# An expert layer's weighted sum of V rows: from diagonal matmuls on TensorE to VectorE, with one 8 KB row per expert

## The chip, the core and the metric
The kernel runs on one core of a Trainium2 chip. A core has a matrix engine (TensorE, PE in the profile; PEld is its weight load), VectorE (DVE), ScalarE (ACT), GpSimd (POOL), a queue engine (SyncE, SP) and 16 DMA engines that move data between HBM and the on-chip memories SBUF and PSUM. Each engine runs its own list of instructions; they meet at semaphores. The metric is the device time of one launch in microseconds, lower is better.

## The reference
One encoder block over 1024 tokens of width 1024 in float32: windowed attention and a pooling mixer, merged, then a layer of single-neuron experts, which is what this case is about. For each token and each of 8 heads, the 16 best of 16384 experts are found by product keys; each expert has a row u and a row v of 1024 numbers.
```python
scores = jnp.einsum('bshpc,hpnc->bshpn', q, sub_keys).astype(jnp.float32)
top_s, top_i = lax.top_k(scores, PEER_TOPK)
cand_s = (top_s[..., 0, :, None] + top_s[..., 1, None, :]).reshape(...)
best_s, best_pos = lax.top_k(cand_s, PEER_TOPK)
gate = jax.nn.softmax(best_s, axis=-1)
u_e = jnp.take(u_table, ic, axis=0)
act = jax.nn.gelu(jnp.einsum('thkd,td->thk', u_e, xc), approximate=False) * gc
v_e = jnp.take(v_table, ic, axis=0)
return jnp.einsum('thk,thkd->td', act, v_e)
```
So each token gathers 128 u rows and 128 v rows of 4 KB: 1.07 GB in all.

## The kernel before
Tokens are worked in 8 tiles of 128 (a token per partition). A first stage projects (lines 234 to 402), a second mixes, adds and routes the first chunk (lines 643 to 920), and a third, from line 970 on, gathers the experts' rows and sums. The third is written for each engine apart; the order on each engine is that of the code, and the semaphores tie them.

**Routing.** A chunk is two heads (CH = 2, four chunks a tile). `search` (line 468) takes the top 16 of each key set with Max8, FindIndex8 and MatchReplace8 on VectorE, `choose` (line 474) combines two sets to 256 candidates, takes their top 16 and computes the row numbers `chosen`. TensorE makes the scores (line 554), ScalarE copies them out of PSUM (line 534). In the third stage the routing of the chunk after runs beside a chunk's heads: `search` behind the first head, `choose` behind the second (`experts_with_route`, line 949).

**A head.** GpSimd copies the row numbers (line 988) and issues 16 indirect DMAs for u rows, then 16 for v rows (line 995); each fetches one row for each of 128 tokens, 512 KB, into one of 8 slots of `u_rows` or of `v_rows`. It waits for the slot first: `u_used` for a u slot, given back by the dot, `v_used` for a v slot, given back by a matmul. VectorE takes the dot of each u row with the normed token (line 1036, an instruction and its accumulator read). ScalarE applies gelu to the 16 dots of the head (line 1087), VectorE multiplies by the gate (`coef`, line 1047), and ScalarE builds for each rank a 128x128 diagonal matrix of `coef` (line 1091, four buffers). TensorE multiplies it with the v row, two matmuls of 512 columns, and adds up all 128 of a tile in two PSUM banks, `acc` (line 1120).

**A tile's end.** VectorE does the first eight dots of the tile that follows (`begin`, line 1025), waits for the last matmul, adds the residual (x2, line 1059), ScalarE takes the sum of squares and its root (lines 1099, 1101), VectorE scales (y, line 1064) and SyncE stores (line 978). The tiles are a loop on each engine, the last one outside it.

## Time and profile before
| | us |
|---|---|
| median of 3 runs | 4024.06 |
| least and most of the runs | 4023.6, 4029.91 |
| span of the profiled execution | 4027.4 |
| busy: TensorE, VectorE, ScalarE, GpSimd | 2988.9, 1962.9, 786.2, 2212.9 |

The span is the time from the first to the last instruction of the one execution that was traced; it is 0.1% over the median of the runs, so next to nothing lies around it. A share of busy time is a mean over three stages that differ, so the table of stretches is read for the third stage by itself. In the time line a row has a start, a length, the engine, the source line, the operation and, in brackets, how long the engine had been idle and what ended that; "issue" there means that the engine waited for nothing that the trace shows. A dot appears as a custom instruction, with its accumulator read behind it. The lengths of neighbours on VectorE overlap a little, so the distance from start to start is what counts. A busy GpSimd instruction of line 995 is the making of a DMA's descriptors and not the transfer.

### The profile page before, as it was taken

The page shows a single profiled execution, that of the slowest core. Times are in us where ns is not written, and L with a number is a line of the kernel's source. Part 1 is how long each engine was busy: PE and PEld are TensorE (multiplying, and loading weights), DVE is VectorE, ACT ScalarE, POOL GpSimd, SP SyncE. Part 2 cuts the span into 40 slices and gives each one's busy share as a digit, 9 for nine tenths or more (in the row PEclk, how much of TensorE's full clock was granted, in tenths as well). Part 3 has the DMA queues.
Part 4 walks back from the last instruction along what each step waited for, and adds up shares of the span by engine and source line. Part 5 has one row for each costly group of instructions (what it writes and reads, how often), then busy time and mean ns, then how long its engine had stood idle before and what let it go on. Part 6 is the DMA issues. An engine that isn't in the chain of part 4 may idle for free.

```text
span 4027.4 us, 32912 instructions
## 1 busy us (share of the span) xinstructions
PE 2988.9 (74%) x7656; PEld 1397.8 (35%) x7656; DVE 1962.9 (49%) x4434; ACT 786.2 (20%) x1718; POOL 2212.9 (55%) x2170
## 2 busy tenths in 40 slices
PE   8999999966667667667667676677677767776766
PEld 4444655522233233233323332333233323333322
DVE  0111333245655555555555555555555555555553
ACT  1111222211212121212121212121212121222111
POOL 0000000046666766666766766766666666677665
PEclk9999899988888888888888888888888888888887
DMA  5122523269999999899989998999999999999997
GB/s 204 44 86 99 213 102 102 88 223 350 358 346 330 347 341 340 317 351 350 338 323 347 326 349 324 338 343 349 332 346 349 351 328 348 339 349 334 351 351 289
DMA packets 329423, 1177.79 MB, mean 292 GB/s; under 512 B 35648, under 2 KB 43456, under 8 KB 324992
## 3 DMA queue, kind: packets, MB, share of 16 engines
q0 software_dynamic: 299152, 1091.44, 74.1%
q1 hardware_dynamic: 30192, 85.56, 5.9%
q14 instruction: 62, 0.51, 0.0%
q8 instruction: 17, 0.28, 0.0%
HBM read 1154.05 MB, written 22.81 MB: 292 GB/s over the span
## 4 chain that ended last, share of the span: by engine, by line
issue 34%; POOL 21%; DMA 10%; PE 9%; DVE 3%; POOLq 1%; ACT 1%; ACTq 0%; DVEq 0%
POOL region L995 21%; DMA region<-in_peer_u,rowid 10%; PE bank L1120 9%; DVE region L1036 2%; ACT diag L1091 1%; POOLq L993 1%; POOLq L56 1%; POOL rowid L988 0%; DVE coef L1047 0%; DVE x L1059 0%; PE bank L567 0%; ACT y L1099 0%; ACT gelu L1087 0%; DVE dots L1036 0%; DVE weight L1021 0%
## 5 line engine op out<-in xcount | busy, mean ns | idle before, releaser
L1120 PE MATMUL bank<-region,diag 128*128 128x512 f32 x4096 | 1909.2, 629 | 872.5 <-ACT diag L1091 872.5
L1036 DVE CUSTOM_DVE_ANT_0 region<-region,h_now 128x1024 f32<-128x1024 f32 x1024 | 1251.5, 1226 | 1288.3 <-DMA region<-in_peer_u,rowid 1237.3
L1120 PEld LDWEIGHTS bank<-region,diag 128*128 128x128 f32 x4096 | 825.0, 203 | 1936.9 <-issue 1661.3
L995 POOL DMA_INDIRECT region<-in_peer_v,rowid x1024 | 1052.1, 1027 | 634.1 <-PE bank L1120 450.2
L995 POOL DMA_INDIRECT region<-in_peer_u,rowid x1024 | 1117.9, 1092 | 350.3 <-issue 292.2
L1091 ACT ACTIVATE diag<-ident,coef 128x128 f32<-128x128 f32 x1024 | 390.1, 399 | 1172.8 <-PE bank L1120 1141.7
L375 PE MATMUL bank<-region,hT 128*128 128x512 f32 (+1 forms) x896 | 362.3, 565 | 9.3 <-ACT hT L313 5.8
L567 PE MATMUL bank<-region 128*128 128x512 f32 x512 | 242.5, 629 | 67.6 <-DVE x L1059 53.2
L688 POOL DMA_DIRECT2D x_scratch<-x x8 | 4.3, 534 | 460.9 <-DVE x L907 460.9
L375 PEld LDWEIGHTS bank<-region,hT 128*128 128x128 f32 x896 | 169.6, 191 | 191.7 <-issue 181.0
L1087 ACT ACTIVATE gelu<-dots 128x16 f32<-128x16 f32 x64 | 13.8, 216 | 914.1 <-DVE dots L1036 914.1
L567 PEld LDWEIGHTS bank<-region 128*128 128x128 f32 x512 | 102.2, 203 | 200.6 <-issue 191.7
L545 ACT ACTIVATE region<-bank 128x512 f32<-128x512 f32 x96 | 57.3, 597 | 351.3 <-PE bank L567 284.3
L274 POOL DMA_DIRECT2D gate_scratch<-region x7 | 3.8, 539 | 210.6 <-ACT region L307 210.6
L782 PE MATMUL bank<-region,mT 128*128 128x512 f32 x256 | 112.0, 595 | 6.8 <-ACT mT L825 6.8
L765 PE MATMUL bank<-region 128*128 128x512 f32 x256 | 113.2, 600 | 3.2 <-DVE gates_in L896 2.6
L364 DVE TENSOR_TENSOR region<-bank,region 128x512 f32<-128x512 f32 x32 | 21.9, 691 | 154.8 <-PE bank L375 154.8
L1036 DVE DVE_READ_ACCUMULATOR2_ANT dots<- 128x1 f32 x1024 | 84.7, 83 | 0.0
L355 DVE COPY u_sb<-bank 128x512 f32<-128x512 f32 x8 | 5.5, 692 | 154.5 <-PE bank L375 154.5
L782 PEld LDWEIGHTS bank<-region,mT 128*128 128x128 f32 x256 | 48.0, 190 | 66.0 <-issue 64.0
L765 PEld LDWEIGHTS bank<-region 128*128 128x128 f32 x256 | 48.5, 192 | 62.2 <-issue 58.0
L907 DVE TENSOR_TENSOR x<-bank,xres 128x512 f32<-128x512 f32 x16 | 11.0, 691 | 103.0 <-PE bank L782 103.0
(124 smaller groups left out, 1599.2 us busy)
## 6 DMA issues: line engine op xcount, KB each, us to landing
region<-in_peer_u,rowid POOLq DMA_INDIRECT x1024, 6.2
region<-in_peer_v,rowid POOLq DMA_INDIRECT x1024, 5.9
region<-in_bias_table SPq DMA_DIRECT2D x8, 1538.0 KB, 8.2
region<-in_w_gate SPq DMA_DIRECT2D x4, 2048.0 KB, 21.8
gates_in<-gate_scratch SPq DMA_DIRECT2D x8, 1024.0 KB, 5.9
region<-in_w_query SPq DMA_DIRECT2D x1, 8192.0 KB, 28.1
gate_scratch<-region POOLq DMA_DIRECT2D x7, 1024.0 KB, 4.1
region<-u_scratch SPq DMA_DIRECT2D x8, 768.0 KB, 9.5
```

The costliest lines, as they stand in the source:

```text
L56: engine.sem_inc(passed, 1)
L364: nc.vector.tensor_tensor(gates[:, part], bank[:, :], bg[:, part], ALU.add).then_inc(by_dve.free, 1)
L375: last = nc.tensor.matmul(bank[:, 0:n], hT[:, k, :], w[:, k, :], start=(k == 0), stop=(k == KC - 1))
L545: nc.scalar.activation(to, bank[:, :], ACT.Copy).then_inc(ring.free, 1)
L567: last = nc.tensor.matmul(bank[:, :], h2T[:, k * P:(k + 1) * P], wq_sb[:, k, c * BANK:(c + 1) * BANK], start=(k == 0), stop=(k == KC - 1))
L765: last = nc.tensor.matmul(bank[:, :], of[:, k, :], wb_sb[:, b, k, c * BANK:(c + 1) * BANK], start=(k == 0), stop=(k == AC - 1))
L782: last = nc.tensor.matmul(bank[:, :], mT[:, k, :], wo_sb[:, k, c * BANK:(c + 1) * BANK], start=(k == 0), stop=(k == KC - 1))
L993: pool.wait_ge(used, g * TOPK + j + 1)
L995: pool.indirect_dma_start(ring_rows[:, slot, :], None, table[:, :], bass.IndirectOffsetOnAxis(rowid[:, s, j:j + 1], 0)).then_inc(arrived[s ...
L1036: nc.vector.tensor_tensor_reduce(out=u_rows[:, slot, :], in0=u_rows[:, slot, :], in1=h2_now, scale=1.0, scalar=0.0, op0=ALU.mult, op1=ALU.add,
L1091: nc.scalar.activation(diag[:, j % DIAGS, :], ident[:, :], ACT.Copy, scale=coef[:, s, j:j + 1]).then_inc(diag_ready, 1)
L1120: last = nc.tensor.matmul(acc[c][:, :], diag[:, j % DIAGS, :], v_rows[:, slot, c * BANK:(c + 1) * BANK], start=(hd == 0 and j == 0), stop= ...
```

## The change
The two tables are laid side by side, so a row is u and v of one expert, 8 KB. GpSimd issues one indirect DMA of 1 MB for each rank into a ring of eight slots of 8 KB per partition (the same memory as the two rings before). A slot is given back when its v half has been added. The diagonals and their matmuls are gone: `acc` is a tile in SBUF, and VectorE adds coef times the v half with one `scalar_tensor_tensor` a row (`add_pair`), each waiting for the one before. Work goes by pairs of ranks: two dots, then the two adds of the pair before. ScalarE makes `coef` for each pair: a gelu of two columns and two copies scaled by the gate. The routing is cut into steps, which stand between the pairs, on VectorE in `route_first` and `route_second`. The gates have two buffers (`weight`, with `weight_free`), and `normalise` of chunk 0 runs at the end of the second stage.
```diff
-                  w_out, norm2_g, w_query, sub_keys_t, peer_u, peer_v, norm_final_g,
+                  w_out, norm2_g, w_query, sub_keys_t, peer_uv, norm_final_g,
...
-        weight = keep("weight", [P, CK])
+        weight = keep("weight", [P, 2, CK])
...
+            def top16(k, sets, values, to, to_index, done):
+                for i in range(sets):
+                    if k == 0:
+                        last = nc.vector.max(to[:, i, 0:8], values[:, i, :])
+                    elif k == 1:
+                        last = nc.vector.max_index(to_index[:, i, 0:8], to[:, i, 0:8], values[:, i, :])
...
+            def search(t, c, k):
+
+                if k == 0:
+                    topk.begin(t * CHUNKS + c)
+                    ring.emptied(dve, t, 3 * c + SCORE)
+                else:
+                    topk.wait(dve)
+                top16(k, CS, scores, top, topi, topk.add if k < 4 else lambda last: last.then_inc(scores_used, 1))
+
...
+            def choose(t, c, k):
...
+            def normalise(t, c):
...
+                dve.wait_ge(weight_free, chunk + 1)
+                nc.vector.tensor_tensor(weight[:, c % 2, :].rearrange("p (h k) -> p h k", h=CH), per_head,
...
+                    dve.sem_inc(weight_free, 2)
+                    normalise(0, 0)
...
-        u_rows, v_rows = (take(RING * D).rearrange("p (s n) -> p s n", s=RING) for _ in range(2))
+        rows_uv = take(RING * 2 * D).rearrange("p (s n) -> p s n", s=RING)
...
-        DIAGS = 4
-        diag = keep("diag", [P, DIAGS, P])
+        PAIRS = TOPK // 2
+        acc = keep("acc", [P, D])[:, :]
...
+        rows_in = [sem(f"rows_in{i}") for i in range(RING)]
+        rows_used, dots_ready = sem("rows_used"), sem("dots_ready")
+        ids_ready, gelu_ready, coef_ready = (sem(n) for n in ("ids_ready", "gelu_ready", "coef_ready"))
...
-        acc = psum[4:6]
...
+        def chunk_after(t, hd, last):
+            ahead, c = divmod(hd // CH + 1, CHUNKS)
+            return None if last and ahead else (t + ahead, c)
...
-                    for table, ring_rows, arrived, used in ((peer_u, u_rows, u_in, u_used), (peer_v, v_rows, v_in, v_used)):
-                        for j in range(TOPK):
-                            slot = j % RING
-                            pool.wait_ge(used, g * TOPK + j + 1)
-                            settle(pool, passed)
-                            pool.indirect_dma_start(ring_rows[:, slot, :], None, table[:, :],
-                                                    bass.IndirectOffsetOnAxis(rowid[:, s, j:j + 1], 0)
-                                                    ).then_inc(arrived[slot], 16)
+                    for j in range(TOPK):
+                        slot = j % RING
+                        pool.wait_ge(rows_used, g * TOPK + j + 1)
+                        settle(pool, passed)
+                        pool.indirect_dma_start(rows_uv[:, slot, :], None, peer_uv[:, :],
+                                                bass.IndirectOffsetOnAxis(rowid[:, s, j:j + 1], 0)
+                                                ).then_inc(rows_in[slot], 16)
...
+                    dot_pair(t * PEER_HEADS, 0, 0)
...
+                def dot_pair(g, s, p):
+                    for j in (2 * p, 2 * p + 1):
                         slot = j % RING
-                        dve.wait_ge(u_in[slot], slot_value(g, j))
-                        nc.vector.tensor_tensor_reduce(out=u_rows[:, slot, :], in0=u_rows[:, slot, :], in1=h2_now,
+                        dve.wait_ge(rows_in[slot], slot_value(g, j))
+                        row = rows_uv[:, slot, 0:D]
+                        nc.vector.tensor_tensor_reduce(out=row, in0=row, in1=h2_now,
                                                        scale=1.0, scalar=0.0, op0=ALU.mult, op1=ALU.add,
-                                                       accum_out=dots[:, s, j:j + 1]).then_inc(u_used, 1)
-
-                def step(t, hd, route):
-                    g, s = t * PEER_HEADS + hd, hd % 2
-                    dot(g, s, range(0 if hd else RING, TOPK))
-                    if s == 0:
-                        normalise(t, hd // CH)
-                        dve.wait_ge(weight_ready, t * CHUNKS + hd // CH + 1)
-                    dve.wait_ge(gelu_ready, g + 1)
-                    nc.vector.tensor_tensor(coef[:, s, :], gelu[:, s, :], weight[:, s * TOPK:(s + 1) * TOPK], ALU.mult
-                                            ).then_inc(coef_ready, 1)
-                    route()
+                                                       accum_out=dots[:, s, j:j + 1]).then_inc(dots_ready, 1)
+
+                def add_pair(g, s, p, first=False):
+                    dve.wait_ge(coef_ready, g * TOPK + 2 * p + 2)
+                    for j in (2 * p, 2 * p + 1):
+                        row = rows_uv[:, j % RING, D:2 * D]
+                        by = coef[:, s, j:j + 1]
+                        dve.wait_ge(rows_used, RING + g * TOPK + j)
+                        if first and j == 0:
+                            nc.vector.tensor_scalar(acc, row, by, None, ALU.mult).then_inc(rows_used, 1)
+                        else:
+                            nc.vector.scalar_tensor_tensor(out=acc, in0=row, scalar=by, in1=acc,
+                                                           op0=ALU.mult, op1=ALU.add).then_inc(rows_used, 1)
+
+                def route_first(of, p):
+                    if p == 3:
+                        search(*of, 0)
+                    elif p == 4:
+                        search(*of, 1)
+                        search(*of, 2)
+                    elif p == 5:
+                        search(*of, 3)
+                        search(*of, 4)
+                    elif p == 6:
+                        choose(*of, 0)
+                        choose(*of, 1)
+                    elif p == 7:
+                        choose(*of, 2)
+                        choose(*of, 3)
+
+                def route_second(of, p):
+                    if p == 0:
+                        choose(*of, 4)
+                        choose(*of, 5)
+                    elif p == 1:
+                        choose(*of, 6)
+                        choose(*of, 7)
+                        choose(*of, 8)
+                    elif p == 2:
+                        choose(*of, 9)
+                    elif p == 3:
+                        choose(*of, 10)
+                        choose(*of, 11)
+                    elif p == 5:
+                        normalise(*of)
 
                 def end(t, last):
-                    if not last:
-                        begin(t + 1)
-                    dve.wait_ge(v_used, RING + HK * (t + 1))
+                    dve.wait_ge(rows_used, RING + HK * (t + 1))
                     dve.wait_ge(x1_copied, t + 1)
                     dve.wait_ge(rstd_ready, t + 1)
-                    for c in range(2):
-                        part = slice(c * BANK, (c + 1) * BANK)
-                        nc.vector.tensor_tensor(x2[:, part], acc[c][:, :], x1_now[:, part], ALU.add).then_inc(x2_ready, 1)
+                    nc.vector.tensor_tensor(x2, acc, x1_now, ALU.add).then_inc(x2_ready, 2)
                     dve.wait_ge(rms_ready, t + 1)
...
+                def tile(t, last):
+                    for hd in range(PEER_HEADS):
+                        of = chunk_after(t, hd, last)
+                        g = t * PEER_HEADS + hd
+                        for p in range(PAIRS):
+                            if hd or p:
+                                dot_pair(g, hd % 2, p)
+                            if p:
+                                add_pair(g, hd % 2, p - 1, first=hd == 0)
+                            elif hd:
+                                add_pair(g - 1, (hd - 1) % 2, PAIRS - 1)
+                            if of and hd % CH == 0:
+                                route_first(of, p)
+                            elif of:
+                                route_second(of, p)
+                            if hd == PEER_HEADS - CH - 1 and p == 6 and not last:
+                                norm(t + 1)
+                    if not last:
+                        begin(t + 1)
+                    add_pair(t * PEER_HEADS + PEER_HEADS - 1, (PEER_HEADS - 1) % 2, PAIRS - 1)
+                    end(t, last)
...
+                def coefficients(t, hd, p):
                     g, s = t * PEER_HEADS + hd, hd % 2
-                    if s == 0:
-                        route()
-                    act.wait_ge(u_used, RING + TOPK * (g + 1))
-                    nc.scalar.activation(gelu[:, s, :], dots[:, s, :], ACT.Gelu).then_inc(gelu_ready, 1)
-                    act.wait_ge(coef_ready, g + 1)
-                    for j in range(TOPK):
-                        act.wait_ge(v_used, g * TOPK + j + 1 + RING - DIAGS)
-                        nc.scalar.activation(diag[:, j % DIAGS, :], ident[:, :], ACT.Copy, scale=coef[:, s, j:j + 1]
-                                             ).then_inc(diag_ready, 1)
-                    if s == 1:
-                        route()
+                    pair = slice(2 * p, 2 * p + 2)
+                    act.wait_ge(dots_ready, g * TOPK + 2 * p + 2)
+                    nc.scalar.activation(gelu[:, s, pair], dots[:, s, pair], ACT.Gelu).then_inc(gelu_ready, 1)
+                    act.wait_ge(gelu_ready, g * PAIRS + p + 1)
+                    for j in (2 * p, 2 * p + 1):
+                        nc.scalar.activation(coef[:, s, j:j + 1], gelu[:, s, j:j + 1], ACT.Copy,
+                                             scale=weight[:, hd // CH % 2, s * TOPK + j:s * TOPK + j + 1]
+                                             ).then_inc(coef_ready, 1)
...
+                def tile(t, last):
+                    start(t)
+                    for hd in range(PEER_HEADS):
+                        of = chunk_after(t, hd, last)
+                        if hd == PEER_HEADS - CH - 1 and not last:
+                            measure(t + 1)
+                        if hd % CH == 0:
+                            act.wait_ge(weight_ready, t * CHUNKS + hd // CH + 1)
+                        if of and hd % CH == 0 and of[1] == 0:
+                            turned(of[0])
+                        for p in range(PAIRS):
+                            coefficients(t, hd, p)
+                            if of and hd % CH == 0 and 1 <= p <= 3:
+                                search(*of, p - 1)
+                            if of and hd % CH == 1 and p == 2:
+                                choose(*of)
+                        if hd % CH == 1:
+                            act.wait_ge(coef_ready, (t * PEER_HEADS + hd + 1) * TOPK)
+                            act.sem_inc(weight_free, 1)
+                    end(t, last)
...
+                def tile(t, last):
+                    for hd in range(0, PEER_HEADS, CH):
+                        of = chunk_after(t, hd, last)
+                        if of and of[1] == 0:
+                            turn_h2(of[0])
+                        if of:
+                            for use in (QUERY, QUERYT, SCORE):
+                                search(*of, use)
...
-        "peer_u": a["peer_u"][0], "peer_v": a["peer_v"][0], "norm_final_g": a["norm_final_g"],
+        "peer_uv": np.concatenate([a["peer_u"][0], a["peer_v"][0]], axis=1), "norm_final_g": a["norm_final_g"],
```
On VectorE, in the middle of a tile at a chunk's first head, before: `in7` is the last slot of the ring, the rows with only `dots` are accumulator reads, `coef` is the gate's product, and the whole of `choose` follows in one piece.
```order
L1036 ISA dots 128x1
L1036 ISA region,dots<-region,h_now 128x1024 [waits u_rows_in7]
L1036 ISA dots 128x1
L1046 REGISTER_ALU
L1047 TENSOR_TENSOR coef<-gelu,weight 128x16 [waits gelu_ready]
L477 REGISTER_ALU
L479 CAST topf<-topi 128x64 [waits scores_used]
L480 TENSOR_TENSOR region<-top 128x512
L51 REGISTER_ALU
L462 MAX best<-region 128x8 [waits topk_steps]
```
The same engine now, sixth pair of a chunk's first head: `acc` is the sum, `coef_ready` comes from ScalarE, `rows_used` is counted by the adds themselves.
```order
L1035 ISA region,dots<-region,h_now 128x1024 [waits rows_in4]
L1035 ISA dots 128x1
L1035 ISA region,dots<-region,h_now 128x1024 [waits rows_in5]
L1035 ISA dots 128x1
L1044 REGISTER_ALU [waits coef_ready]
L1048 SCALAR_TENSOR_TENSOR acc<-region,coef,acc 128x1024 [waits rows_used]
L1044 REGISTER_ALU
L1048 SCALAR_TENSOR_TENSOR acc<-region,coef,acc 128x1024 [waits rows_used]
L481 REGISTER_ALU
L482 CAST topf<-topi 128x64 [waits scores_used]
L483 TENSOR_TENSOR region<-top 128x512
```
Two adds stand behind every two dots, and a piece of the routing (here the start of `choose`) behind the adds, where all of `choose` stood behind sixteen dots.

On GpSimd, the end of one head and the start of the next, before: `u_rows_used` is counted by dots and `v_rows_used` by matmuls.
```order
L995 DMA region<-in_peer_u,rowid 128x1024 [waits u_rows_used]
L995 DMA region<-in_peer_v,rowid 128x1024 [waits v_rows_used] x16
L988 ISA
L988 COPY rowid<-region 128x16
L989 REGISTER_ALU
L993 REGISTER_ALU [waits ids_ready]
L995 DMA region<-in_peer_u,rowid 128x1024 [waits u_rows_used]
```
Now:
```order
L1006 DMA region<-in_peer_uv,rowid 128x2048 [waits rows_used]
L1000 ISA
L1000 COPY rowid<-region 128x16
L1001 REGISTER_ALU
L1004 REGISTER_ALU [waits ids_ready]
L1006 DMA region<-in_peer_uv,rowid 128x2048 [waits rows_used]
```
The sixteen v rows are gone, each of the sixteen DMAs left has 2048 columns, and all wait for `rows_used`, which the adds count.

## Rows read from the trace of the kernel before
**Rows 1.** Stretch table, experts' stage: length, busy per engine, clock, DMA share, GB/s
```profile
846.00:4025.00 3179.00, 2196.58 (x5009) 970.46 (x5007) 1774.38 (x4090) 619.06 (x1369) 2178.10 (x2107) 0.84 0.93 340
```

**Rows 2.** Time line of GpSimd: start, length, instruction, idle before and its releaser
```profile
2887.32 0.94 POOL L995 DMA_INDIRECT region<-in_peer_u,rowid  x1 [0.30 <-issue]
...
2925.58 0.94 POOL L995 DMA_INDIRECT region<-in_peer_v,rowid  x1 [0.78 <-PE bank L1120]
```

**Rows 3.** Wait list from 1000 us on: who waited for whom, total, times, longest
```profile
POOL region L995 <- PE bank L1120: 427.6, 428, 6.4
```

**Rows 4.** Page, costliest groups: busy, mean ns, idle before, releaser
```profile
L1120 PE MATMUL bank<-region,diag 128*128 128x512 f32 x4096 | 1909.2, 629 | 872.5 <-ACT diag L1091 872.5
...
L995 POOL DMA_INDIRECT region<-in_peer_v,rowid x1024 | 1052.1, 1027 | 634.1 <-PE bank L1120 450.2
...
L995 POOL DMA_INDIRECT region<-in_peer_u,rowid x1024 | 1117.9, 1092 | 350.3 <-issue 292.2
...
L1091 ACT ACTIVATE diag<-ident,coef 128x128 f32<-128x128 f32 x1024 | 390.1, 399 | 1172.8 <-PE bank L1120 1141.7
```

**Rows 5.** Time line, dots end to end beside GpSimd's issues
```profile
2459.20 1.22 DVE L1036 CUSTOM_DVE_ANT_0 region<-region,h_now 128x1024 f32<-128x1024 f32 x1
...
2459.24 1.99 POOL L995 DMA_INDIRECT region<-in_peer_v,rowid  x1 [0.30 <-issue]
...
2460.34 1.22 DVE L1036 CUSTOM_DVE_ANT_0 region<-region,h_now 128x1024 f32<-128x1024 f32 x1
...
2461.53 1.99 POOL L995 DMA_INDIRECT region<-in_peer_v,rowid  x1 [0.30 <-issue]
```

**Rows 6.** Groups by form, VectorE, experts' stage: the scaled sum of the output
```profile
L1064 DVE SCALAR_TENSOR_TENSOR y<-x,small,final_gain 128x1024 f32<-128x1024 f32 x8 | 10.3, 1285 | 0.3
```

**Rows 7.** Time line and a group of VectorE: dependent and independent neighbours
```profile
2317.81 1.22 DVE L498 TENSOR_TENSOR region<-half_f,iota_sb 128x1024 f32<-128x1024 f32 x1
...
2319.07 1.29 DVE L504 TENSOR_TENSOR region<-region,topf 128x512 f32<-128x512 f32 x2
...
2321.90 0.17 DVE L518 RECIPROCAL small<-small 128x1 f32<-128x1 f32 x1
...
2322.10 1.28 DVE L520 SCALAR_TENSOR_TENSOR region<-region,small,gain 128x1024 f32<-128x1024 f32 x1
...
549.87 1.13 DVE L863 SCALAR_TENSOR_TENSOR region<-bank,region 128x128 f32<-128x128 f32 x4
...
L863 DVE SCALAR_TENSOR_TENSOR region<-bank,region 128x128 f32<-128x128 f32 x32 | 9.0, 344 | 0.9 <-PE bank L708 0.9
```

**Rows 8.** Stretch table: one search, one choose, one normalise
```profile
2467.04:2472.80 5.76, 5.16 (x8) 2.29 (x9) 5.17 (x32) 1.68 (x5) 0.60 (x1) 0.64 0.46 183
...
2311.44:2321.98 10.54, 9.81 (x17) 4.32 (x18) 9.47 (x29) 2.48 (x7) 7.21 (x8) 0.71 0.98 359
...
2466.07:2466.68 0.61, 0.00 (x0) 0.00 (x0) 0.54 (x5) 0.22 (x1) 0.00 (x0) 0.50 1.03 410
```

**Rows 9.** Time line of VectorE: first dot, a tile's end, the last output
```profile
838.33 0.69 DVE L1028 COPY h_now<-region 128x1024 f32<-128x1024 f32 x1 [5.21 <-PEq L643]
...
845.64 1.23 DVE L1036 CUSTOM_DVE_ANT_0 region<-region,h_now 128x1024 f32<-128x1024 f32 x1 [6.61 <-DMA region<-in_peer_u,rowid]
...
2450.18 0.16 DVE L1061 RECIPROCAL small<-small 128x1 f32<-128x1 f32 x1 [2.82 <-ACT small L1101]
...
2456.90 1.23 DVE L1036 CUSTOM_DVE_ANT_0 region<-region,h_now 128x1024 f32<-128x1024 f32 x1 [5.23 <-issue]
...
4023.06 1.28 DVE L1064 SCALAR_TENSOR_TENSOR y<-x,small,final_gain 128x1024 f32<-128x1024 f32 x1
```

**Rows 10.** Stretch table: 8 us with full DMA engines
```profile
2908.00:2916.00 8.00, 2.46 (x3) 1.18 (x4) 6.95 (x19) 1.49 (x5) 5.97 (x6) 0.50 1.00 366
...
2948.00:2956.00 8.00, 4.33 (x18) 2.15 (x16) 6.75 (x11) 3.07 (x4) 6.20 (x6) 0.99 1.00 395
```

**Rows 11.** Line 995: time from issue to landing
```profile
DMA to landing us min/median/max: 4.1/6.1/10.5
```

275 lines of the change are left out of this document (118 added, 157 removed).

## The prediction
> **What bounds the kernel now.** I read the table of stretches first, then the groups of instructions, the waits and the time line of GpSimd. The experts' stage, from the first dot at 845.6 us to the end, is 3179 of the span's 4027.4 us [rows 1]: eight tiles of 128 gathered pairs of rows, about 397 us each. The change is there and almost nowhere else. In that stage the DMA engines are busy 93% of the time at 340 GB/s, TensorE 69%, GpSimd 69%, VectorE 56% [rows 1]. The reader is tempted to call it bound by DMA. The time line of GpSimd says otherwise: a typical u row is issued 0.30 + 0.94 = 1.24 us behind the one before, and the 0.30 is GpSimd's own, no wait; the last 8 v rows of a head come 0.78 + 0.94 = 1.72 us apart, each released by a matmul of TensorE [rows 2]. So the pace is that of GpSimd's 2048 issues and of TensorE giving v slots back, for which GpSimd waits 428 us [rows 3]. VectorE, the engine that gets the added work, is free for 44% of the stage.
>
> **What the change removes.** 4096 matmuls of 0.629 us (1909 us of TensorE), 1024 diagonals of 0.40 us on ScalarE, and 1024 of the 2048 indirect DMAs, 1.03 and 1.09 us of GpSimd in the mean [rows 4]. With them goes the wait of GpSimd for TensorE. None of these engines stands on the new path: GpSimd's issues become 1024 x (0.30 + 1.0 to 2.0) = 1330 to 2360 us, TensorE keeps only the routing's matmuls, and ScalarE does a gelu of two columns and two copies of one for each pair of rows: at no more than a diagonal's 0.40 us each, 1.2 us in a pair's 5 us.
>
> **What it adds to VectorE, and the sum.** For each pair of rows VectorE now runs dot, dot, add, add. I work with the distance from start to start, not with durations.
> - A dot behind a dot starts 1.146 us later although it lasts 1.22: the last 0.08 us overlap [rows 5].
> - The add is a scalar_tensor_tensor of 128x1024 with all operands in SBUF. That form stands in the trace: 1285 ns [rows 6]. The two adds of a pair are a chain through acc, so the second waits for the first to end. Such a wait on the own engine costs some 0.04 us: the instruction at 2317.81 of 1.22 us is followed at 2319.07, and 2321.90 + 0.17 at 2322.10 [rows 7]. What follows the second add is independent of it; four instructions of the same op with 128 columns, 344 ns each, fill 1.13 us, so they start 0.26 apart, 0.08 under their duration [rows 7]. The second add thus costs 1.205.
> - A pair: 2 x 1.146 + 1.285 + 0.04 + 1.205 = 4.82 us; 512 pairs: 2468 us. Bounds: with nothing overlapped and 0.10 us for the handover (the mean of the routing's waits, below) 2 x 1.23 + 2 x 1.285 + 0.10 = 5.13, 2627 us in all; with every add at 1.205, 4.70, 2406 us. I take 4.82, since all its terms are read from the nearest forms.
> - The routing of the chunk after (search, choose, normalise) stays, cut into ten pieces between the pairs. One chunk of it fills 5.76 + 10.54 + 0.61 = 16.9 us, of which VectorE is busy 15.2; the other 1.7 are some 17 waits for its own results, 0.10 each [rows 8]. Between 15.2 and 16.9, then; about half of the waits fall away, as a piece begins long after the one before: 16.1. 31 chunks: 499 us.
> - A tile's end: x2 in one instruction 1.22 (two SBUF inputs of 1024 columns, as at 2317.81 [rows 7]), the wait for ScalarE's square root 2.82, reciprocal 0.16 + 0.04, y 1.285: 5.5 us, eight times, 44. Between tiles: norm 0.17 + 1.28 [rows 7], the copy of h2 0.69, and 5.23 us after the loop's branch, in which VectorE waits for nothing that the trace shows [rows 9]: 7.4 us, seven times, 52.
> Together 2468 + 499 + 44 + 52 = 3063 us. Ahead of it 845.6 us as before, and 1.3 us because the first transfer is twice as long; behind it 3 us of the last store, as now (4027.4 less 4023.06 + 1.28) [rows 9]. That is 3913 if no row is ever late.
>
> **What late rows add.** A row is now 1 MB. At a DMA share of 0.99 to 1.00 the trace shows 366 to 395 GB/s [rows 10], so 2.65 to 2.87 us a row, 5.3 to 5.7 a pair, against VectorE's 4.82 without routing and 4.82 + 1.0 on average with it. So DMA has 1 to 9% to spare over a chunk, but not in each stretch: seven of the sixteen pairs of a chunk have no piece of routing or a short one. There VectorE asks for 34.3 us of work while DMA needs 37 to 40; the 3 to 6 us come out of rows that landed ahead while the pieces ran. How far ahead is set by the ring: eight slots, and a slot is free only when its add is done, a pair after its dot. Bounds: 0, and 2 us in each of 32 chunks, 64 us. At the start the ring is empty, some 8 us more. I take 24 + 8: 3945 us.
>
> Edits at nothing: coef on ScalarE (a pair of lead, above; without it every pair would wait about 1 us, 500 us); routing on TensorE, which is not waited for in other chunks than a tile's first; normalise of chunk 0 ahead of the barrier, hidden behind the store of x1 that GpSimd waits for; the first add of a tile without accumulation, -0.6 us a tile.
>
> GpSimd's issue is where a busier VectorE bites. In [rows 5] VectorE runs dots end to end and GpSimd's issues grow from 0.94 to 1.99 us: each starts just behind a dot's start and ends 0.89 us after the next dot's start, while the dots keep their 1.146. The price is up to one VectorE instruction for each issue, 0.30 + 1.29 + 0.89 = 2.5 us against 3.0 us that VectorE needs for a row: hidden. The Trainium skill, "SBUF — State Buffer", section "Who interferes with whom", says that a VectorE instruction with two SBUF inputs and a GpSimd instruction that reads SBUF lock each other out, whoever starts first holding the port for its whole instruction. The trace agrees for GpSimd and not for VectorE. Taken word for word, the rule would also have VectorE wait for whole GpSimd instructions, and that is a rival below.
>
> **The rivals.**
> 1. The ring comes round too slowly (slower). From a pair's first dot to the release of its second slot are 4.82 + a piece of 1.0 + 2.29 + 2.6 = 10.7 us; then 0.78 until GpSimd is there, up to 2.0 for its issue, and the landing. Now an issue takes 4.1, 6.1 or 10.5 us to land (least, median, longest, issue included) [rows 11]; with the issue's 0.94 off and twice the bytes (+1.4) that is 4.6, 6.6 or 11. The loop over four pairs is 17, 19 or 23.4 us, the 1.1 taken off by which the second dot starts later; VectorE needs 4 x 5.8 = 23.3. It decides once landing takes over 11 us after the issue; at 13 us four pairs take 25.4 us, 128 x 25.4 + 96 + 850 = 4197. Against it: the median is far from it.
> 2. The DMA engines bound it. If rows of 8 KB came no faster than today's 340 GB/s, a row takes 3.08 us: 1024 x 3.08 = 3158 plus 850 is 4008, and with the ends of tiles half uncovered 4050. For it: a share of 0.93; against it: 395 GB/s in 8 us, and GpSimd's pace of 1.25 us a row.
> 3. The joints of the chain of adds cost the upper bound, 5.13 a pair: 3945 + 159 = 4104. For it: no row here has dot and add in turn.
> 4. VectorE is held by GpSimd: 1024 issues of 0.94 us, half of it met: +480, 4425. Against it: dots 1.146 apart across three issues [rows 5]. It is the Trainium skill's rule of above, word for word.
>
> **How the numbers follow.** About 0.2% (8 us) is what a measurement here can tell from no change. Forecast 0.63 (3885 to 4015, all faster); rival 1 0.14 (slower; its mild form 4040 to 4100); rival 2 0.13 (a third each way); rival 3 0.07 (partly same, else slower); rival 4 0.03. Faster: 0.63 + 0.05 of rival 2 + 0.02 of rival 3 = 0.70; same 0.05 + 0.03 of the same two; slower the rest, 0.22. The span's 4027.4 is 0.1% over the median of 4024.06, which I leave out. The range to leave two in ten out is 3885 to 4080.
>
> **What would show it.** VectorE busy 93 to 97% of the stage from 847 us and pairs 4.8 us apart where no piece stands; adds of 1285 ns; waits of VectorE for rows under 70 us; TensorE busy under 350 us in the stage; DMA share near 0.88; GpSimd issues mostly 1.0 to 2.2 us. Wrong, if VectorE waits for rows over 100 us (rivals 1 and 2: told apart by whether the DMA share is under or over 0.95), or if adds or dots lie further apart than 1.32 with no wait named (3, 4).

## The result

The changed kernel took 3886.91 us (median of 4 runs, 3884.28 to 3889.69) against 4026.98 for the kernel before: a ratio of 0.9647, 95% interval 0.9634 to 0.9661. The forecast was 3945, with 3885 to 4080 as its range. The direction was right and the gain, 140 us, is 1.8 times the one forecast: the median lies 2 us inside the range's lower end, and 0.9647 of the 4024.06 us that the forecast started from is 3882, 3 us outside it. The profiled execution has a span of 3882.3 us; the account below is made against that.

The experts' stage after, in the table of stretches (length, busy us of TensorE, its weight load, VectorE, ScalarE and GpSimd with their instructions, granted clock, DMA share, GB/s); it answers to [rows 1]:
```profile
846.00:3885.00 3039.00, 353.14 (x908) 186.25 (x908) 2920.71 (x5037) 562.96 (x1823) 1376.58 (x1081) 0.55 0.93 355
```
VectorE is busy 2921 of 3039 us, 96%, where it was 56%; TensorE fell from 2197 to 353. The DMA share is 0.93 as before, at 355 GB/s in place of 340: the same share says nothing on whether the rows set the pace, as the first experiment shows.

The costliest groups of the page after (busy us, mean ns, idle before, and by whom it ended), answering to [rows 4]:
```profile
L1006 POOL DMA_INDIRECT region<-in_peer_uv,rowid x1024 | 1362.6, 1331 | 1638.0 <-DVE acc L1048 1341.8
L1048 DVE SCALAR_TENSOR_TENSOR acc<-region,coef,acc 128x1024 f32<-128x1024 f32 x1016 | 1302.6, 1282 | 18.3
L1035 DVE CUSTOM_DVE_ANT_0 region<-region,h_now 128x1024 f32<-128x1024 f32 x1024 | 1212.3, 1219 | 43.3 <-issue 26.8
```
1024 issues in place of 2048, of 1.33 us in the mean; GpSimd now waits 1342 us for adds. An add lasts 1282 ns, where 1285 was read from [rows 6].

The time line of VectorE in a pair without routing (start, length, instruction), answering to [rows 5]:
```profile
2844.61 1.22 DVE L1035 CUSTOM_DVE_ANT_0 region<-region,h_now 128x1024 f32<-128x1024 f32 x1
...
2845.76 1.22 DVE L1035 CUSTOM_DVE_ANT_0 region<-region,h_now 128x1024 f32<-128x1024 f32 x1
...
2846.90 2.60 DVE L1048 SCALAR_TENSOR_TENSOR acc<-region,coef,acc 128x1024 f32<-128x1024 f32 x2
2849.42 1.22 DVE L1035 CUSTOM_DVE_ANT_0 region<-region,h_now 128x1024 f32<-128x1024 f32 x1
```
And GpSimd beside it:
```profile
2844.18 1.32 POOL L1006 DMA_INDIRECT region<-in_peer_uv,rowid  x1 [2.34 <-DVE acc L1048]
2845.81 1.98 POOL L1006 DMA_INDIRECT region<-in_peer_uv,rowid  x1 [0.30 <-issue]
2848.99 1.32 POOL L1006 DMA_INDIRECT region<-in_peer_uv,rowid  x1 [1.20 <-DVE acc L1048]
```
Dot, dot, two adds, next dot: 1.15 + 1.14 + 2.52 = 4.81 us; the forecast had 4.82. The issue at 2845.81 starts inside a dot and takes 1.98 us, and the dot and adds beside it are as long as elsewhere.

What VectorE waited for from 846 us on (total us, times, longest):
```profile
DVE region L1035 <- issue: 26.8, 6, 5.4
DVE small L1089 <- ACT small L1148: 22.6, 8, 2.8
DVE region L1035 <- DMA region<-in_peer_uv,rowid: 5.4, 7, 1.2
DVE region L513 <- DVE found L511: 4.7, 28, 0.2
DVE acc L1046 <- ACT coef L1139: 3.1, 3, 1.8
```
Rows are waited for 5.4 us in this list; the rest is the branch between tiles, the square root, and small change. VectorE's own instructions are the time.

### The profile page after: what moved, and what is told of

Read it like the earlier page. It is cut to its first block, busy times and chain, and to the rows that moved or that the text cites. A ratio compares the mean times of both kernels' runs of the same rounds, so it can differ in the third digit from the quotient of the medians.

```text
span 3882.3 us, 23322 instructions
## 1 busy us (share of the span) xinstructions
PE 1146.0 (30%) x3560; PEld 613.2 (16%) x3560; DVE 3110.6 (80%) x5386; ACT 731.4 (19%) x2173; POOL 1413.4 (36%) x1146
## 4 chain that ended last, share of the span: by engine, by line
DVE 52%; issue 22%; DMA 3%; DVEq 1%; ACT 1%; POOL 0%; POOLq 0%; ACTq 0%
DVE region L1035 22%; DVE acc L1048 18%; DMA region<-in_peer_uv,rowid 3%; DVE region L461 1%; DVE found L511 1%; DVE topi L459 1%; DVE topi L465 1%; DVE pos L459 1%; DVE top L463 1%; DVE dots L1035 1%; DVE region L506 1%; DVE top L457 1%; DVE best L463 1%; DVE pos L465 0%; DVE region L483 0%
## 5 line engine op out<-in xcount | busy, mean ns | idle before, releaser
L1006 POOL DMA_INDIRECT region<-in_peer_uv,rowid x1024 | 1362.6, 1331 | 1638.0 <-DVE acc L1048 1341.8
L1048 DVE SCALAR_TENSOR_TENSOR acc<-region,coef,acc 128x1024 f32<-128x1024 f32 x1016 | 1302.6, 1282 | 18.3
L1035 DVE CUSTOM_DVE_ANT_0 region<-region,h_now 128x1024 f32<-128x1024 f32 x1024 | 1212.3, 1219 | 43.3 <-issue 26.8
L595 PE MATMUL bank<-ident,region 128*128 128x128 f32 x128 | 31.9, 397 | 1880.7 <-ACT region L562 1880.7
L1136 ACT ACTIVATE gelu<-dots 128x2 f32<-128x2 f32 x512 | 104.3, 204 | 2353.6 <-DVE dots L1035 2353.5
L595 PEld LDWEIGHTS bank<-ident,region 128*128 128x128 f32 x128 | 20.6, 198 | 1907.0 <-ACT region L562 1907.0
L590 PE MATMUL bank<-region 128*128 128x512 f32 x512 | 268.7, 685 | 24.8 <-ACT region L554 16.4
L1139 ACT ACTIVATE coef<-gelu,weight 128x1 f32<-128x1 f32 x1024 | 246.1, 287 | 16.7
L577 PE MATMUL bank<-ident,region 128*128 128x128 f32 x64 | 14.8, 407 | 516.6 <-DVE region L537 516.6
L590 PEld LDWEIGHTS bank<-region 128*128 128x128 f32 x512 | 113.0, 228 | 162.3 <-issue 162.3
L784 PE MATMUL bank<-region 128*128 128x512 f32 x256 | 113.2, 600 | 3.3 <-DVE gates_in L919 2.7
L577 PEld LDWEIGHTS bank<-ident,region 128*128 128x128 f32 x64 | 11.9, 212 | 519.2 <-issue 519.2
L600 PE MATMUL bank<-region 128*128 128x128 f32 x256 | 61.4, 415 | 105.9 <-ACT region L562 105.9
```

The costliest lines, as they stand in the source:

```text
L590: last = nc.tensor.matmul(bank[:, :], h2T[:, k * P:(k + 1) * P], wq_sb[:, k, c * BANK:(c + 1) * BANK], start=(k == 0), stop=(k == KC - 1))
L600: last = nc.tensor.matmul(bank[:, i * P:(i + 1) * P], qT[:, i, :], sk_sb[:, c * CS + i, :], start=True, stop=True)
L784: last = nc.tensor.matmul(bank[:, :], of[:, k, :], wb_sb[:, b, k, c * BANK:(c + 1) * BANK], start=(k == 0), stop=(k == AC - 1))
L1006: pool.indirect_dma_start(rows_uv[:, slot, :], None, peer_uv[:, :], bass.IndirectOffsetOnAxis(rowid[:, s, j:j + 1], 0)).then_inc(rows_in[s ...
L1035: nc.vector.tensor_tensor_reduce(out=row, in0=row, in1=h2_now, scale=1.0, scalar=0.0, op0=ALU.mult, op1=ALU.add, accum_out=dots[:, s, j:j ...
L1048: nc.vector.scalar_tensor_tensor(out=acc, in0=row, scalar=by, in1=acc, op0=ALU.mult, op1=ALU.add).then_inc(rows_used, 1)
```

## The experiments

Theory V: VectorE's instructions set the pace and rows only just keep up. Theory D: the DMA engines, at 0.93, already do. A time of one run carries no interval. "After" is the changed kernel, 3886.9 us; the kernel before, run again beside the experiments, took 4027.5 to 4031.8 us, so differences of a few us between sittings are not read. The edits are shown shortened.

### What bounds the changed kernel

**e1, thin adds.**
```diff
-   scalar_tensor_tensor(out=acc, in0=row, scalar=by, in1=acc,
+   scalar_tensor_tensor(out=acc[:, 0:64], in0=row[:, 0:64], scalar=by, in1=acc[:, 0:64],
```


> Edit: of the changed kernel, every add but a tile's first works on 64 of its 1024 columns; so 960 columns of the weighted sum are left out. Everything else, the rows fetched above all, stays. Theory V (VectorE's own instructions set the pace, rows only just keep up): about 1.0 us is taken from each of 1016 adds; the time falls until the rows themselves set it. The last chunk of the changed kernel, which has no routing, lands a row each 2.55 us, so 1024 x 2.55 = 2611, with 844 ahead and some 40 for tile ends 3495 us; 3450 to 3560. Theory D (the DMA engines, at a share of 0.93 in the stage, already set the pace): no change, 3870 to 3890 us.

Measured: 3489.63 us (one run). Its experts' stage in the table of stretches:
```profile
846.00:3487.00 2641.00, 362.05 (x911) 191.96 (x909) 1965.77 (x5039) 562.67 (x1823) 1191.56 (x1082) 0.56 0.99 409
```
The kernel leaves out 960 of the sum's 1024 columns and fetches every row. 397 us less than after, so D falls. A row takes 2641 / 1024 = 2.58 us at 409 GB/s and a share of 0.99: that is the pace of the rows alone, and the changed kernel stands 397 us above it, with a share of 0.93.

The Trainium skill, "DMA: Bandwidth & Descriptors", section "Where 436 GB/s comes from", gives about 358 GB/s as one core's half of what an HBM stack has, and says that between HBM and SBUF the HBM side binds. Read as a bound for this kernel's one core, the changed kernel's 355 would look like it. 409 GB/s over a whole stage in e1 say that it is none here.

**e6, adds of 896 columns.** The same edit with 896 in place of 64.

> Edit: of the changed kernel, every add but a tile's first works on 896 of 1024 columns; so 128 columns of the weighted sum are left out. Theory V: 0.13 to 0.16 us less for each of 1016 adds, 135 to 160 us, nearly all of it seen since the rows alone need only 3490 us: 3750, 3725 to 3790. Theory D (DMA engines set the pace): 3875 to 3890. A bound that lies between: over 3800.

Measured: 3772.66 us (one run), 114 us less. Add and rows there, first from the groups by form, then from VectorE's wait list:
```profile
L1048 DVE SCALAR_TENSOR_TENSOR acc<-region,coef,acc 128x896 f32<-128x896 f32 x1016 | 1167.4, 1149 | 18.2
```
```profile
DVE region L1035 <- DMA region<-in_peer_uv,rowid: 34.4, 67, 7.8
```
1282 - 1149 = 133 ns by 1016 adds are 135 us; 114 of them are seen. The missing 21 lie behind the dots: from each dot's start to that of the next instruction it is 1206.8 us in all, 1185.3 in the changed kernel; the wait for rows is 34.4 us in place of 5.4. V holds, and shows where it ends: rows begin to be late as soon as VectorE gets lighter.

**e3, dots and adds alternate.**
```diff
-   dot_pair(g, hd % 2, p)         # dot, dot
-   add_pair(g, hd % 2, p - 1)     # add, add
+   for i in range(2):             # dot, add, dot, add
+       dot_row(g, hd % 2, 2 * p + i)
+       add_row(g, hd % 2, 2 * p - 2 + i)
```


> Edit: in each pair dot, add, dot, add in place of dot, dot, add, add; nothing else. In the changed kernel the second add stands 1.316 us behind the first, other neighbours 1.146 and 1.202. Theory V: the joint of 0.114 us goes 504 times, 57 us at most; where rows are only just in time (slack of the second dot 0.02 to 0.3 us in the first four pairs of a chunk) some is given back: 3835 us, 3825 to 3865. Theory D: 3875 to 3890.

Measured: 3833.43 us, 0.9514 of before (0.9478 to 0.955), 53 us under after. VectorE's time line there:
```profile
2846.19 1.21 DVE L1034 CUSTOM_DVE_ANT_0 region<-region,h_now 128x1024 f32<-128x1024 f32 x1
...
2847.33 1.28 DVE L1050 SCALAR_TENSOR_TENSOR acc<-region,coef,acc 128x1024 f32<-128x1024 f32 x1
2848.53 1.22 DVE L1034 CUSTOM_DVE_ANT_0 region<-region,h_now 128x1024 f32<-128x1024 f32 x1
...
2849.67 1.28 DVE L1050 SCALAR_TENSOR_TENSOR acc<-region,coef,acc 128x1024 f32<-128x1024 f32 x1
2850.87 0.86 DVE L463 MAX8 top<-region 128x8 f32<-128x128 f32 x4
```
Both adds are now followed after 1.20 us; the pair takes 4.68. So the joint between two chained adds (1.316 us from start to start in the changed kernel, against 1.202 where a dot follows) cost 0.11 us a pair. Over 504 such joints that is 57 us, and 53 of them went over into the time.

### Which part of the change brought the gain

**e2, the sum back on TensorE, with 8 KB rows.** ScalarE's diagonals and TensorE's matmuls of the kernel before, in the new frame:
```diff
-   add_pair(...)                                           # VectorE
+   activation(diag[:, j % DIAGS, :], ident, Copy, scale=coef[:, s, j:j + 1])   # ScalarE, behind coef
+   for c in range(2):                                      # TensorE, gives the slot back
+       matmul(acc[c], diag[:, j % DIAGS, :], rows_uv[:, j % RING, D + c * BANK:D + (c + 1) * BANK])
+   AHEAD = 3                                               # pairs of dots ahead of a tile's end
```


> Edit: 8 KB rows, the ring, the routing in pieces and coef by pairs stay; the weighted sum goes back to TensorE (ScalarE makes a diagonal for each row, TensorE two matmuls of 512 columns into PSUM, and the matmul gives the slot back); the six first dots of a tile run ahead of the end of the tile before, since the sum ends later than the dots. Theory V: VectorE needs only 2 x 1.15 + 1.0 = 3.3 us a pair, TensorE 4 x 0.629 + 0.7 = 3.2, ScalarE 1.6; so rows set the pace at 2.55 us each: 3495 us, 3460 to 3600, far under the changed kernel. The gain then is that of the 8 KB rows, and the move of the sum to VectorE costs. Theory D: 3870 to 3890, as the DMA engines have nothing left. A third way, that diagonals and matmuls give slots back too late (rival 1 in another form): over 3700.

Measured: 3595.00 us, 0.8923 of before (0.8888 to 0.8958): 292 us faster than after, at the slow end of what was expected. The expectation counted half of TensorE's work: a pair has eight matmuls in the trace, which the time line shows as 3.60 us; the mechanism it gives stands without it. Since the matmuls end later than the dots, this form also runs six dots ahead of a tile's end where the changed kernel runs two, so the 292 us compare two whole arrangements. Two rows of its wait list:
```profile
DVE top L457 <- ACT region L562: 306.1, 31, 22.8
ACT y L1140 <- DVE x L1082: 108.3, 8, 14.8
```
and its stretch table:
```profile
846.00:3590.00 2744.00, 2160.71 (x5020) 898.11 (x5020) 1707.33 (x4023) 879.85 (x2847) 1256.53 (x1084) 0.96 0.96 394
```
The two waits, VectorE's for the scores and ScalarE's for the finished sum, are the suspects for the 105 us over e1; e8 and e10 take one each.

**e8, the routing's steps later.** Against e2, with VectorE's search and choose moved from pair 3 to pair 7 on:
```diff
-   if hd % CH == 0 and of and p < 3: search(*of, p)                 # TensorE
+   if hd % CH == 0 and of and p in (0, 2, 4): search(*of, p // 2)
-   if of and hd % CH == 0 and 1 <= p <= 3: search(*of, p - 1)       # ScalarE
+   if of and hd % CH == 0 and p in (2, 4, 6): search(*of, p // 2 - 1)
```

> Edit: 8 KB rows with the sum on TensorE, and each step of the routing (scores on TensorE, copy on ScalarE, search on VectorE) one to two pairs later than the step that it waits for, so that ScalarE's copies don't hold up the diagonals behind them: in the run before ScalarE waited 7 us a chunk for the query's matmuls and VectorE 10 us for the scores. Theory: with that wait gone the rows set the pace; the share of the DMA engines goes from 0.96 to 0.99 and the time from 3595 to 3520 us, 3490 to 3570. Rival: the rows are late for another reason (slots given back late by TensorE, 3.6 us of matmuls in a pair): 3580 to 3610.

Measured: 3595.37 us, 0.8916 (0.889 to 0.8942): no difference. The 31 waits of VectorE for the scores, 306 us, are gone from the stage, and the wait for rows grew from 662 to 950:
```profile
DVE region L1040 <- DMA region<-in_peer_uv,rowid: 662.4, 560, 8.2
```
```profile
DVE region L1040 <- DMA region<-in_peer_uv,rowid: 949.6, 661, 10.4
```
VectorE had waited for scores in time in which it would have waited for rows. The 306 us were not on the path; the rival that the expectation names as cause, slots given back late by the matmuls of a pair, isn't shown by this either.

**e10, coefficients ahead of a tile's end.**
```diff
+   early(t + 1)     # ScalarE: gelu, coef and diagonals of two pairs of the next tile
    end(t, last)     # waits for the finished sum
```


> Edit: 8 KB rows with the sum on TensorE, and ScalarE makes the coefficients and diagonals of the first two pairs of the tile that follows before it waits for the finished sum of the last one (it waited 14 us there, eight times, and the DMA share in the 100 us with a tile's end is 0.88 in place of 0.96). If the tile's end is what keeps this form over the 3490 us of the rows alone: 9 us less at each of 7 ends, 3595 - 63 = 3530, 3500 to 3560. If not: 3585 to 3605.

Measured: 3536.33 us, 0.8781 (0.8762 to 0.8799): the fastest here, 351 us under after and 47 over the rows alone. Its stage, and ScalarE's wait for the finished sum:
```profile
846.00:3533.00 2687.00, 2152.64 (x5020) 895.23 (x5020) 1708.77 (x4023) 886.63 (x2851) 1266.61 (x1083) 0.98 0.98 402
```
```profile
ACT y L1140 <- DVE x L1082: 39.4, 8, 5.3
```
The wait fell from 108 to 39 us and the DMA share rose from 0.96 to 0.98. The tile's end was 59 of the 105 us that kept e2 from the pace of the rows; the other 47 are open.

**e4, 4 KB rows with the sum on VectorE.**
```diff
-   indirect_dma_start(rows_uv[:, slot, :], None, peer_uv, ...).then_inc(rows_in[slot], 16)
+   for i, table in enumerate((peer_u, peer_v)):
+       indirect_dma_start(rows_uv[:, slot, i * D:(i + 1) * D], None, table, ...).then_inc(rows_in[slot], 16)
```


> Edit: the sum on VectorE, the ring and the routing in pieces stay; each row comes as two DMAs of 4 KB from two tables, as before the change, into the two halves of a slot. Theory V with GpSimd's price: 2048 issues of 0.30 + 0.94 to 1.99 us, in the changed kernel 1.33 in the mean, so four in a pair take 6.5 us where VectorE needs 5.8 with routing: GpSimd sets the pace, 512 x 6.5 + 850 + 40 = 4220 us, 4000 to 4350. If the size of a row doesn't matter (the gain came from taking TensorE out of the loop): 3880 to 3900.

Measured: 3994.15 us (one run). Slower than after by 107, but 226 less than expected: GpSimd's instructions are 2339 / 2107 = 1.11 us in the mean, not 1.33. Its stretch and GpSimd's wait:
```profile
846.00:3990.00 3144.00, 362.33 (x914) 192.40 (x912) 2935.91 (x5039) 562.43 (x1823) 2338.58 (x2107) 0.55 0.94 344
```
```profile
POOL region L1007 <- issue: 585.3, 1876, 1.9
```
(2339 + 585) / 3144: GpSimd is taken for 93% of the stage with making descriptors and going from one to the next; its waits for adds are 112 us and, for a tile's first add, 33 more.

**e7, 4 KB rows with the sum on TensorE.** Both edits together: the kernel before in the new frame (one ring, coef by pairs, routing in pieces).

> Edit: the kernel with 8 KB rows and the sum on TensorE, but with each row as two DMAs of 4 KB from two tables. That is the kernel before with the new order alone (one ring, coef by pairs, routing in pieces). If GpSimd's issues then set the pace: 2048 x (1.15 to 1.25 + 0.30) = 2970 to 3175, with 844 ahead and 30 behind 3840 to 4050 us. If the gain of 430 us came from the new order and not from the size of a row: 3590 to 3650.

Measured: 3964.53 us (one run).
```profile
846.00:3960.00 3114.00, 2290.64 (x5020) 949.02 (x5020) 1719.96 (x4023) 881.05 (x2847) 2276.78 (x2108) 0.92 0.94 347
```
GpSimd is taken here for (2277 + 552) / 3114 = 91% of the stage (552 us is its idle time marked "issue"). Set beside the kernel before, the frame alone is worth some 60 us of 4027. The four corners:

| | sum on TensorE | sum on VectorE |
|---|---|---|
| 4 KB rows | 3965 (e7) | 3994 (e4) |
| 8 KB rows | 3595 (e2) | 3887 (after) |

With 4 KB rows GpSimd's 2048 issues hide nearly everything, and where the sum is taken hardly counts. With 8 KB rows it counts 292 us. The change joins the frame's 60 us and a part worth 370 (from e7 to e2) with one that costs 292.

### The routing in pieces, and the ring

**e5, the routing in two late blocks.**
```diff
    def route_first(of, p):
-       if p == 3: search(*of, 0)        # and so on to p == 7
+       if p == 7:
+           for k in range(5): search(*of, k)
    def route_second(of, p):
-       if p == 0: choose(*of, 4), choose(*of, 5)        # and so on to p == 5
+       if p == 7:
+           for k in range(12): choose(*of, k)
+           normalise(*of)
```


> Edit: of the changed kernel, the routing's pieces go back into two blocks, all of the search behind the last pair of a chunk's first head, all of choose and normalise behind the last pair of the second. Theory V (VectorE's own instructions set the pace): the waits of the routing for its own results come back, 16.9 against 15.4 us a chunk, 31 x 1.5 = 47 us; and no piece stands between the first pairs, so a ring that cannot run ahead makes each of about 12 pairs of a chunk 4.9 in place of 4.81 us, 31 x 1.2 = 37 us more: 3970 us, 3930 to 4010. If the cutting is worth nothing (waits hidden elsewhere): 3880 to 3895.

ScalarE's step of `choose` moves along, from the second head's third pair to its last. Measured: 4222.25 us, 1.0468 of before (1.0438 to 1.0498): 335 us slower than after, where 83 were expected. From GpSimd's wait list and, below, VectorE's:
```profile
POOL region L1006 <- DVE acc L1048: 988.9, 394, 7.9
POOL rowid L1000 <- DVE region L513: 695.2, 31, 25.4
```
```profile
DVE region L1035 <- DMA region<-in_peer_uv,rowid: 279.9, 79, 7.9
```
The second row does not exist in the changed kernel: 22 us in each chunk GpSimd waits for the row numbers, and no row of the next chunk can be fetched. VectorE then waits 280 us for rows, where it waits 5 in the changed kernel. The expectation had looked at VectorE's own instructions alone.

**e9, the routing in two early blocks.** Against e5, with ScalarE's step back at the third pair:
```diff
    def route_second(of, p):
-       if p == 7:
+       if p == 2:
            for k in range(12): choose(*of, k)
-           normalise(*of)
+       elif p == 5:
+           normalise(*of)
```

> Edit: of the changed kernel, the routing again in blocks, but placed so that the row numbers are ready as early as before this edit: all of the search behind the last pair of a chunk's first head, all of choose behind the third pair of the second head, normalise behind the sixth. The run with late blocks lost 335 us; in it GpSimd waited 695 us, 22 us a chunk, for the row numbers. Theory R (that loss was the ring standing empty while the row numbers were made): with the numbers early it goes, and only the 1.5 us a chunk of waits for own results comes back, 47 us, and up to 50 us of bunching since no slot is given back for 5.8 and 10.5 us: 3950 us, 3925 to 4000. Rival S (blocks cost in themselves, as VectorE's stretches without routing ask for more than the rows give): 4100 to 4230.

Measured: 3943.71 us, 0.9789 (0.9769 to 0.9808), 57 over after. In GpSimd's list the wait for row numbers is gone:
```profile
POOL region L1006 <- DVE acc L1048: 1297.0, 452, 12.7
POOL region L1006 <- POOL rowid L1000: 36.3, 41, 0.9
```
So of e5's 335 us, 278 were the place and 57 the cutting. VectorE's time line, added up from start to start, shows where the 57 lie (the two spans differ by 59): the routing takes 39 us more, 16.6 us a chunk against 15.4, and not the 47 expected (20 of the 39 are waits for its own results, 16 the fewer pieces, 93 in place of 310, at whose end the next instruction starts 0.08 us early); the dots, each up to the next instruction's start, take 13 more, the first dot comes 4.5 later, and the tile ends take 2 more.

**e11, a ring of four.**
```diff
-RING = 8
+RING = 4
```

> Edit: of the changed kernel, four slots in place of eight. This tests the formula of rival 1: a slot comes round only after dot, a pair's delay, add, GpSimd's issue and the landing. By the formula with the changed kernel's own numbers: 9.4 us from a pair's first dot to the release of its first slot (two dots, two adds, a piece of routing, two dots, one add), 0.5 until GpSimd is there, 1.3 + 0.3 + 0.94 for two issues, 4.5 for the landing at low load, less the 1.15 by which the second dot starts later: 15.8 us for two pairs where VectorE needs 11.6; 256 x 15.8 + 845 + 90 = 4980 us, 4800 to 5200. If the ring's length doesn't matter: 3890.

Measured: 7281.82 us (one run), far over the 4980 of the formula. The time line of VectorE and, under it, of GpSimd:
```profile
2501.56 1.22 DVE L1035 CUSTOM_DVE_ANT_0 region<-region,h_now 128x1024 f32<-128x1024 f32 x1 [4.68 <-DMA region<-in_peer_uv,rowid]
...
2505.00 1.23 DVE L1035 CUSTOM_DVE_ANT_0 region<-region,h_now 128x1024 f32<-128x1024 f32 x1 [2.21 <-DMA region<-in_peer_uv,rowid]
...
2506.15 2.60 DVE L1048 SCALAR_TENSOR_TENSOR acc<-region,coef,acc 128x1024 f32<-128x1024 f32 x2
...
2514.14 1.23 DVE L1035 CUSTOM_DVE_ANT_0 region<-region,h_now 128x1024 f32<-128x1024 f32 x1 [3.05 <-DMA region<-in_peer_uv,rowid]
```
```profile
2508.24 1.33 POOL L1006 DMA_INDIRECT region<-in_peer_uv,rowid  x1 [10.09 <-DVE acc L1048]
2509.87 0.93 POOL L1006 DMA_INDIRECT region<-in_peer_uv,rowid  x1 [0.31 <-issue]
2520.80 1.32 POOL L1006 DMA_INDIRECT region<-in_peer_uv,rowid  x1 [10.00 <-DVE acc L1048]
```
A pair takes 2514.14 - 2501.56 = 12.6 us. The add that frees the slot stands behind the dots of the next pair, so the dots run a pair ahead of the slots: a ring of four slots leaves one pair of lead, not two, and each pair waits for issue and landing anew. The formula put the pair between a dot and its add at VectorE's own pace; where the ring binds, that pair is itself as long as the loop makes it. A ring of eight leaves three pairs, not the four of the prediction's rival 1.

In the changed kernel that loop can be seen where there is no routing, in its last chunk. The chain of work that ended last, in order of time (start, length, what):
```profile
3838.56 1.21 DVE acc L1048
...
3840.57 0.57 POOL region L1006
...
3842.20 10.03 DMA region<-in_peer_uv,rowid
...
3853.48 1.21 DVE acc L1048
```
From one add to the one that depends on it through the ring 14.92 us, for three pairs: 4.97 a pair, where VectorE needs 4.81. The last seven pairs are that far apart, 4.90 to 4.98 us, the twelve before them 4.81 but for one, so it costs 1 us in all. The landing is 10 us where the DMA engines are full, with a share of 1.01 from 3780 to 3860 us (8.1, 9.2 and 10.0 us from issue to landing, least, median and longest, between 3800 and 3860 us; 5.7, 6.6 and 7.9 between 1840 and 1880, amid pieces of routing). At the 414 GB/s of that stretch two rows take 5.07 us, so the engines alone would ask for as much: whether ring or engines set these pairs, the runs don't tell.

## Why the forecast was right in direction and short in size

The sum of the prediction against the time line after, where each distance from start to start is added up by kind:

| term | forecast | measured |
|---|---|---|
| ahead of the first dot | 846.9 | 844.3 |
| 512 pairs | 2468 | 2459 |
| routing, 31 chunks | 499 | 476 |
| tile ends and between tiles | 96 | 87 |
| late rows and coefficients | 32 | 13 |
| last store | 3 | 3 |
| together | 3945 | 3882 |

- **The bound before.** Right: GpSimd's issues, and TensorE's giving back of v slots. In the kernel before GpSimd's idle time without a wait was
```profile
POOL region L995 <- issue: 475.2, 1530, 0.7
```
so with 2178 us busy it was taken for 83% of the stage, and 450 us of waits for matmuls [rows 4] are another 14%. In the new frame 4 KB rows stay at 3965 to 3994 whichever engine sums (e4, e7), at 93% and 91% of GpSimd's time. One reading was off: the 4096 matmuls of 0.629 us overlap, and 1909 / 4096 is 0.47 us each; no term hangs on it.
- **A pair at 4.82.** Right to 0.01 us, with its joint: dots 1.146, adds 1.32 and 1.20. e3 took the joint away and got its price back. Rival 3 (5.13) is out.
- **The routing at 16.1 a chunk.** This step failed in its size: 476 / 31 = 15.4, 23 us in all under the forecast. The half of the waits that it let fall away is not what was off: idle times inside the pieces are 1.05 us a chunk, against 1.71 in e9's blocks. It added up durations, and left out the overlap that it counts for the dots: the dot behind a piece starts before the piece's last instruction ends,
```profile
1824.88 0.28 DVE L461 MATCH_REPLACE8 region<-top,region 128x128 f32<-128x128 f32 x1
1825.07 1.22 DVE L1035 CUSTOM_DVE_ANT_0 region<-region,h_now 128x1024 f32<-128x1024 f32 x1
```
0.08 us in the mean, which over the 310 pieces of 31 chunks is 24 us.
- **Late rows at 24 + 8.** This step failed in its size too, and for a wrong duration: it put a row at 2.65 to 2.87 us from [rows 10], stretches of 4 KB rows, where e1 shows 2.58 over a stage; and it took 24 between bounds of 0 and 64, where the rows that landed ahead carry a stretch without pieces: in the last chunk twelve pairs go by, all but one at 4.81 us, before the pairs grow longer. Measured: 5.4 us of named waits for rows, 4.2 of them for the first rows of all, 3.1 for coefficients, and some 4 in gaps too short for the list. The bound of zero was nearer.
- **The range's lower end.** That is what made the forecast miss. 3913 with no late row, less 28 for a routing with no waits, is 3885: the range ended where two terms were at their lower bounds, and held nothing for the others. The pairs (with the first add of a tile, which takes 0.75 us), the tile ends and the start were together 21 us too high, all to the same side. The bound of 4.70 a pair, worked out in the text, never entered the range.
- **Rival 1, the ring.** Not what happened: rows are waited for 5.4 us. Its price came from a loop over four pairs; it is three (e11, and the chain above), so a landing that is too long costs a pair a third of the excess and not a fourth. Of the 14.92 us round, 4.89 are not the landing, and three pairs of VectorE without routing are 14.43, so there the loop reaches VectorE's pace at a landing of 9.5 us; the forecast's 11 was for pairs with a mean piece of routing. Only the last seven pairs of all come to that.
- **Rival 2, the DMA engines.** Out: e1 shows the rows alone at 3490.
- **Rival 4, VectorE held by GpSimd.** Out: dots and adds keep 1.15 and 1.20 beside issues of 1.32 and 1.98 us (0.93 in e11 at 2509.87, where neither runs beside it). It was the word-for-word reading of the Trainium skill, "SBUF — State Buffer", section "Who interferes with whom"; the trace agrees with it on GpSimd's side alone.
- **"None of these engines stands on the new path."** True for the changed kernel, and yet the step that hid most: the prediction counted the removal of TensorE's work as free and never asked what 8 KB rows would bring with the sum left on TensorE. e2 and e10 answer it: 3595 and 3536.
- **The signs named.** VectorE 96% (93 to 97 forecast), waits for rows under 70 us, issues of 1.33: as said. The DMA share is 0.93, not 0.88, and TensorE's 353 us are just over the 350.

## What to carry to other kernels

When a change does two things, price each alone and both together: here fewer, larger DMAs took GpSimd off the path, and only then did it matter that VectorE had been given the sum. Work goes best to the engine that is off the path after the change, not the one that was idle before it. For a ring, count how far the reader runs ahead of the step that frees the slot, and take that off the ring's length. And carry every term's lower bound into the range, not only those of the terms that look uncertain.

## What was not expected of the hardware

- Rows of 8 KB came at 409 GB/s over a whole stage (e1) and 414 over 80 us of the changed kernel's last chunk; with 4 KB rows 395 over 8 us was the best of [rows 10]:
```profile
3780.00:3860.00 80.00, 0.00 (x0) 0.00 (x0) 78.95 (x103) 11.62 (x51) 47.47 (x35) 0.50 1.01 414
```
- A DMA share of 0.93 to 0.94 went with 340, 344, 347 and 355 GB/s (before, e4, e7, after), where GpSimd or VectorE was taken for 91% of the stage or more or, before, GpSimd for 98% with its waits for matmuls; e1 and e10 went on to 0.99 with 409 and 0.98 with 402. A share of 0.93 doesn't show that the DMA engines set the pace.
- The granted clock of TensorE in the experts' stage is 0.55 in the changed kernel, where TensorE does little but routing: most of the stage at 1.2 GHz; in e10, with the sum on it, 0.98. VectorE's wait list has no wait for the scores that the routing's matmuls make, so no cost of it shows.

Left open: a ring of more than eight slots was not tried, as eight fill the 64 KB per partition that the kernel keeps for it, nor a second pair of banks for the sum. In e10 TensorE waits 81 us, seven times, for the residual add that frees the banks; that makes it a suspect for the last 47 us, and no more.
